# Three loads issued one stage earlier in a one-core transformer layer

**Trace summary.** One profiled execution on the slowest core, in us unless ns is written; L12 is line 12 of the kernel. 1 busy time (PEld: TensorE's weight loads), 2 busy tenths in 40 slices (PEclk: granted clock), 3 DMA queues, 4 the chain that ended last, 5 costly groups with the idle time before them and its releaser, 6 DMA issues. The chain is left out here.

```text
span 1973.1 us, 33919 instructions
## 1 busy us (share of the span) xinstructions
PE 1778.9 (90%) x14404; PEld 1219.4 (62%) x14404; DVE 704.7 (36%) x1455; ACT 546.2 (28%) x1034; POOL 194.8 (10%) x158
## 2 busy tenths in 40 slices
PE   7898998999997997899999999998994899999980
PEld 3366566666683456566666666663553788788860
DVE  2435445363442052877883111111114111111116
ACT  3324243332423011776773111100110111111112
POOL 0012011021010030000001211110000100100003
PEclk9999999999897999899999999998995899999995
DMA  7000010100003143000000110104006699999926
GB/s 299 17 33 3 1 37 2 36 2 2 3 3 112 43 106 108 23 1 2 1 1 33 54 43 32 53 0 195 32 33 273 227 358 354 364 352 356 353 105 266
DMA packets 44620, 213.00 MB, mean 108 GB/s; under 512 B 6228, under 2 KB 12756, under 8 KB 34516
## 3 DMA queue, kind: packets, MB, share of 16 engines
q1 hardware_dynamic: 32980, 169.30, 23.8%
q0 software_dynamic: 6912, 25.17, 3.5%
q10 hardware_dynamic: 4608, 16.78, 2.1%
HBM read 172.43 MB, written 33.03 MB: 104 GB/s over the span
## 5 line engine op out<-in xcount | busy, mean ns | idle before, releaser
L2029 PEld LDWEIGHTS ps_exp<-xT,w 128*128 128x128 f32 x2048 | 236.2, 194 | 16.2 <-issue 16.2
L2029 PE MATMUL ps_exp<-xT,w 128*128 128x128 f32 x2048 | 236.5, 277 | 1.0 <-DVE xT L2060 1.0
L335 PE MATMUL ps_recur<-hT,wr 128*128 128x512 f32 x384 | 185.9, 622 | 12.2 <-DVE bk L873 9.6
L335 PEld LDWEIGHTS ps_recur<-hT,wr 128*128 128x128 f32 x384 | 69.9, 195 | 87.4 <-issue 83.5
L1130 PE MATMUL ps_proj<-hT,wslot_p 128*128 128x512 f32 x256 | 112.0, 601 | 12.3 <-DMA wslot_p<-in_w_tiles 12.3
L1715 PE MATMUL ps_out<-wout,mT 128*128 128x512 f32 x256 | 114.2, 606 | 7.9 <-DMA wout<-in_w_out 7.9
L2037 PE MATMUL ps_exp<-w,hid_e 128*128 128x512 f32 x256 | 118.4, 605 | 2.8 <-DVE hid_e L2064 0.9
L1660 DVE TENSOR_TENSOR sg<-ps_merge,sg 128x1024 f32<-128x1024 f32 x16 | 19.6, 1225 | 228.6 <-ACT sg L1631 228.6
L1130 PEld LDWEIGHTS ps_proj<-hT,wslot_p 128*128 128x128 f32 x256 | 49.3, 193 | 75.0 <-issue 74.7
L1427 ACT ACTIVATE prob<-prob,nmin 128x640 f32<-128x640 f32 (+7 forms) x128 | 93.1, 731 | 7.3 <-DVE nmin L1482 5.9
L2064 DVE TENSOR_TENSOR hid_e<-ps_exp,sil 128x256 f32<-128x256 f32 x32 | 13.6, 425 | 221.6 <-ACT sil L2047 221.6
(11 more groups left out here) (312 smaller groups left out, 2814.0 us busy)
## 6 DMA issues: line engine op xcount, KB each, us to landing
w<-in_w SPq DMA_DIRECT2D x32, 2048.0 KB, 11.1
w<-in_w SPq DMA_DIRECT2D x32, 1024.0 KB, 13.7
y_rows<-y ACTq DMA_DIRECT2D x32, 512.0 KB, 10.9
wg<-in_w_tiles SPq DMA_DIRECT2D x8, 1024.0 KB, 4.8
y_rows<-zeros_n SPq DMA_DIRECT2D x15, 512.0 KB, 14.2
wr<-in_w_tiles SPq DMA_DIRECT2D x4, 1536.0 KB, 6.9
hT<-in_xT SPq DMA_DIRECT2D x8, 512.0 KB, 7.1
wslot_p<-in_w_tiles SPq DMA_DIRECT2D x8, 512.0 KB, 3.7
```

The source lines that it names most:

```text
L335: ins = nc.tensor.matmul(ps[:, 6 + h, :], m.wr[:, t, k * P:(k + 1) * P], m.hT[:, k, half(h)], start=(k == 0), stop=(k == KT - 1))
L2029: ins = nc.tensor.matmul(ps[:, 2 + s, f * P:(f + 1) * P], w13[ws][:, c, f * P:(f + 1) * P], xT[s][:, c, :], start=(c == 0), stop=(c == KT ...
```

**Old kernel.**

| what | value |
|---|---|
| time, median of 3 runs | 1975.93 us (1974.32 to 1976.76) |
| the profiled execution's own time | 1974.93 us |
| its span | 1973.1 us |
| mean granted TensorE clock | 0.938 of full speed |
| TensorE (PE) busy | 1778.9 us (90%) |
| VectorE (DVE) busy | 704.7 us (36%) |
| ScalarE (ACT) busy | 546.2 us (28%) |
| GpSimd (POOL) busy | 194.8 us (10%) |
| PE idle ahead of projection's first matmul | 12.28 us |
| PE idle ahead of attention's first 64x128 scores | 7.68 us |
| PE idle ahead of output's first matmul | 7.90 us |

**Reference program.**

```python
h = rms_norm(x, g_mix[l])
p = h @ w_in[l]                                   # q, keys, values, gates, the recurrent mixer's inputs
q = rope(hd(q, N_HEADS_A), positions)             # (kc, ksl, kwn likewise)
k_c = compress(kc, ...); v_c = compress(vc, ...)
o_a = nsa_mixer(q, k_c, v_c, ksl, vsl, kwn, vwn, nsa_g.reshape(bsz, s, N_HEADS_A, 3))   # masked attention, 3 branches
o_b = rwkv7_mixer(p_rwkv, ...)                    # chunked recurrence
merged = jax.nn.sigmoid(gate_a) * (o_a @ w_proj_a[l]) + jax.nn.sigmoid(gate_b) * (o_b @ w_proj_b[l])
x = x + merged @ w_out[l]
h2 = rms_norm(x, g_ffn[l])
x = x + hier_moe(h2, ...)
return rms_norm(x, g_final)
```

**Patch.** The first two of projection's weight tiles are loaded on the queue of recur, into the first two slots of `wr`, once the last of recur's projections (`raw_done` at 24) is done; projection takes `wr` as its slots. The mask tables get buffers that live through project and attend, and are loaded at the end of project's queue. `hT` moves to a longer-lived place; merge loads `w_out` into it once `h_low` says that its eight tiles are split, ahead of the reloads of its own weights; output loads only `x` and its small tables at its start. Merge's gate weights take the first two slots of `wr` too.

```diff
@@ stage_recur, sync
                 sy.wait_ge(g_done, 2 * q)
                 sy.dma_start(lora[:, 1, :], g.lora[:, 2 * q + 1, :]).then_inc(g_in, 16)
+            sy.wait_ge(raw_done, 6 * PAIRS)
+            for s in range(2):
+                sy.dma_start(m.wr[:, s, :], g.w_tiles[:, T_QKV + s, :]).then_inc(m.wp_in[s], 16)
@@ stage_project
-        wslot = sb("wslot_p", [P, 2, KT * P])
+        wslot = m.wr
-        w_in = [sem(f"w_in_p{s}") for s in range(2)]
+        w_in = m.wp_in
@@ stage_project, sync
             sy.dma_start(pos[:], g.pos).then_inc(small_in, 16)
-            for s in range(2):
-                sy.dma_start(wslot[:, s, :], g.w_tiles[:, T_QKV + s, :]).then_inc(w_in[s], 16)
...
                 sy.dma_start(cw1[:, :, f * P:(f + 1) * P], g.cmp_w1[1][:, :, f * P:(f + 1) * P]).then_inc(cw1_v[f], 16)
+            for dst, src in ((m.bias_cmp[:], g.bias_cmp), (m.bias[:], g.bias), (m.bias_win[:], g.bias_win)):
+                sy.dma_start(dst, src).then_inc(m.bias_in, 16)
@@ stage_attend, sync and vector
-            sy.dma_start(bias[:], g.bias).then_inc(const_in, 16)
-            sy.dma_start(bias_win[:], g.bias_win).then_inc(const_in, 16)
-            sy.dma_start(bias_cmp[:], g.bias_cmp).then_inc(const_in, 16)
...
-            dve.wait_ge(const_in, 48)
+            dve.wait_ge(m.bias_in, 48)
@@ stage_merge, sync
             sy.wait_ge(w_low, 2)
             load_gates(sy, g, m, 1)
+            sy.wait_ge(h_low, KT)
+            for k in range(KT):
+                sy.dma_start(m.hT[:, k, :], g.w_out[:, k, :]).then_inc(m.wout_in[k], 16)
             with nc.sync.Fori(1, TURNS) as i:
@@ stage_output
-        wout = sb("wout", [P, KT, D])
+        wout = m.hT
-        w_in = [sem(f"w_in_o{k}") for k in range(KT)]
+        w_in = m.wout_in
@@ stage_output, sync
-            for k in range(KT):
-                sy.dma_start(wout[:, k, :], g.w_out[:, k, :]).then_inc(w_in[k], 16)
-                if k < 2:
-                    sy.dma_start(m.x2[:, k, :], g.x[k * P:(k + 1) * P, :]).then_inc(x_in[k], 16)
+            for t in range(2):
+                sy.dma_start(m.x2[:, t, :], g.x[t * P:(t + 1) * P, :]).then_inc(x_in[t], 16)
@@ program
+            m.hT = sb(late, "hT", [P, KT, S], side="right")
...
-                m.hT = sb(mixers, "hT", [P, KT, S])
                 m.bmT = sb(mixers, "bmT", [P, PAIRS, S])
+                m.wr = sb(mixers, "wr", [P, 3, KT * P])
...
-                m.wg = sb(mixers, "wg", [P, 2, KT * P])
+                m.wg = m.wr[:, 0:2, :]
```

More of the change, by code:

```diff
@@ L1302, in stage_attend @@
         ps_o = psum("ps_o", [P, HALF])
-        bias = sb("bias", [P, S])
-        bias_win = sb("bias_win", [P, (WIN_TILES + 1) * P])
-        bias_cmp = sb("bias_cmp", [P, TT, N_CMP])
+        bias, bias_win, bias_cmp = m.bias, m.bias_win, m.bias_cmp
         prob = sb("prob", [P, P_SLOTS, 2, S])
@@ L1313, in stage_attend @@
         stat_c = sb("stat_c", [P, 3, 2, TT])
-        const_in, padded, gated = sem("const_in_t"), sem("padded"), sem("gated_t")
+        padded = sem("padded")
         scored, evicted, exp_done, scaled, turned, pt_out, weighed, o_out = (
@@ L1533, in load_gates @@
 def load_gates(sy, g, m, f):
-    sy.dma_start(m.wg[:], g.w_tiles[:, bass.ds(2 * f + T_GATE, 2), :]).then_inc(m.wg_in, 16)
+    sy.dma_start(m.wg, g.w_tiles[:, bass.ds(2 * f + T_GATE, 2), :]).then_inc(m.wg_in, 16)
 def stage_merge(nc, g, m):
@@ L2263, in program @@
         with ExitStack() as late:
+            m.hT = sb(late, "hT", [P, KT, S], side="right")
+            m.wp_in = [nc.alloc_semaphore(f"wp_in{s}") for s in range(2)]
+            m.wout_in = [nc.alloc_semaphore(f"wout_in{k}") for k in range(KT)]
+            m.bias_in = nc.alloc_semaphore("bias_in")
             with ExitStack() as mixers:
-                m.hT = sb(mixers, "hT", [P, KT, S])
                 m.bmT = sb(mixers, "bmT", [P, PAIRS, S])
+                m.wr = sb(mixers, "wr", [P, 3, KT * P])
                 with ExitStack() as ctx:
@@ L2269, in program @@
                     m.mu_lo = sb(ctx, "mu_lo", [P, 2])
-                    m.wr = sb(ctx, "wr", [P, 3, KT * P])
                     m.wr_in = nc.alloc_semaphore("wr_in")
@@ L2284, in program @@
                     m.vcmp = sb(ctx, "vcmp", [P, 2, HD])
+                    m.bias = sb(ctx, "bias", [P, S])
+                    m.bias_win = sb(ctx, "bias_win", [P, (WIN_TILES + 1) * P])
+                    m.bias_cmp = sb(ctx, "bias_cmp", [P, TT, N_CMP])
                     stage_project(nc, g, m)
```

**Predicted.** The prediction took TensorE's standstill at stage starts, awaiting loads issued behind the barrier, to set the time where the change acts. Gains of 5.2 + 3.2 + 3.5 + 0.5 = 12.4 us took 1975.9 to 1963.5 us, range 1959.5 to 1967.0.

**After the run.** Run time went down by 0.54%.

| what | before | after |
|---|---|---|
| time, median (lowest to highest) | 1975.75 us (1974.32 to 1976.76, 6 runs) | 1966.59 us (1959.45 to 1966.91, 6 runs) |
| ratio, 95% interval | | 0.9946 [0.9933, 0.9958] |
| profiled execution's own time | 1974.93 us | 1965.49 us |
| its span | 1973.1 us | 1963.7 us |
| mean granted TensorE clock | 0.938 | 0.939 |

The kernel became faster by 9.2 us, or 0.5%; the interval of the ratio stands for 8.3 to 13.2 us, its middle for 10.7 us. TensorE is as busy as before (1780.8 and 1778.9 us); what went is idle time.

The account below looks back on a forecast made before the run.

Parts of the forecast that it names:

- the three waits: At the starts of project, attend and output: waits for loads issued behind the barrier, all on the path; gain 11.9 us.
- The main cause: At stage starts: TensorE stands still until a load lands that could only be issued behind the barrier.
- Project, forecast 5.2 us: Project's start: with weights in SBUF the first matmul starts near 611.1 instead of 616.27; later sine tables cost nothing; 5.2 us.
- Attend, forecast 3.2 us: Attend's start: with masks already there, VectorE follows the first scores at 784.05 instead of starting at 787.27; about 3.2 us.
- Output, forecast 3.5 us: Output's start: with w_out present the first matmul need not wait from 1337.71 to 1341.33; about 3.5 us.
- The clock at output's start: Output's first 5.9 us: a shorter gap keeps the clock up, gaining up to 2.9 us; chance one in three, 0.5 us counted.
- w_out in merge: Merge's load queue: 4 MB of w_out ahead of the reloads, 10 us of queue, covered by the reloads' slack; counted as nothing.
- The way to a slower kernel: Merge: w_out holds up reloads by 10 us and the clock drops for 3 us, ending near 1977 us; slower: 0.01.

**Why the forecast was near, and which of its terms were off.**

The forecast was 1963.5 us with a range of 1959.5 to 1967.0; the measured median is 1966.59 us, inside the range but 0.4 us from its upper end, with a gain of 9.2 us where 12.4 us were expected. As one kernel's executions spread over 10 us, part of this nearness is luck. Stage by stage, the three waits gave 10.6 us where 11.9 us were forecast for them. Matmuls are counted here by the profile's records, two for an fp32 matmul of the kernel's text.

**The main cause holds.** The gain is the removal of three waits for loads that could only be issued behind a stage's barrier. With all three groups of loads back at their old places, in the new buffers, the kernel took 0.9992 [0.9977, 1.0006] of the time before, and project and merge were as long as before within 0.1 us, so no gain of placement or of shared buffers is seen. The lengths of the stages give each group's worth: 3.5 us in project (171.07 to 167.59), 3.4 us in attend (265.94 to 262.59), 3.7 us in output (154.49 to 150.76), 10.6 us together. With one group put back alone its own stage was longer by 3.4, 3.8 and 3.7 us, and merge took 289.66 to 289.70 us throughout. The whole times of these three kernels (1967.18, 1966.61 and 1965.74 us) do not show rises of that size over 1966.59 us; their intervals are some 5 to 7 us wide. The worth of each group thus rests on the stages of one profile a kernel. With all groups back, attend took 268.49 us and output 153.17 us, so the same loads can be worth 5.9 us in attend and 2.4 us in output.

**Project, forecast 5.2 us, measured 3.5 us.** This is the term that was mis-sized. The forecast let the first matmul come 0.15 us behind the stage's opening and TensorE then work through the stage at no further cost. The first matmul came 0.56 us behind the opening, where it had been 5.33 us, so 4.8 us were won and not 5.2. Then 1.3 us went again: the first 256 matmuls took 112.70 us in place of 112.01 us and the 64 of the second compression (the matmuls that condense values into `vcmp`) 9.63 us in place of 9.01 us. Both groups lie on stretches at half the granted clock. At project's start the clock was at 0.50 over 5.2 us of matmuls, where before the change it was at 0.53 over 4.0 us; around the second compression the clock was 0.62 over 9 us in the changed kernel, 0.81 before. With the later start the clock had come back after fewer matmuls, and 1.4 us less at half clock is the 0.7 us of the first group. The loss is no fixed price: with the masks alone put back, and the weights as early, the first 256 matmuls took 112.39 us, the 64 took 9.01 us, and project 166.66 us. In a kernel with four matmuls of its text added at recur's end (and 14 at merge's), the 64 matmuls took 7.38 us at a clock of 1.00 and project 165.30 us, while attend, whose first 32 matmuls took 3.04 in place of 2.00 us, took 264.15 in place of 262.59 us. What sets where the low stretches fall within a stage stays open.

**Attend, forecast 3.2 us, measured 3.4 us.** VectorE's first instruction moved from 5.26 to 1.92 us into the stage, and all of it stayed. The forecast had VectorE follow the first scores; what ended its wait was GpSimd's memset of `prob_c` (1.80 us long from the stage's opening), and the first scores were done 2.04 us into the stage, so the number is nearly the same. How late the last mask lands varies: with the masks alone put back the wait ended 5.9 us into the stage, and with all loads put back 7.2 us.

**Output, forecast 3.5 us, measured 3.7 us.** As forecast, the stage's first matmul starts with the stage (0.04 us behind its opening, before 3.72 us), and the 3.7 us are there at route's start.

**The clock at output's start, forecast with one chance in three and 0.5 us, measured 0.** The gap ahead of output's first matmul did shrink from 7.9 to 4.2 us, but the clock still fell: the first 5.9 us ran at 0.50, as they had at 0.51 before. Fourteen matmuls whose results are not used, placed at merge's end so that the gap was 1.06 us, kept it at 1.00, and output took 147.87 in place of 150.76 us: the 2.9 us of the forecast are real, but the change itself does not reach them. The Trainium skill, "TensorE: Matmul & The Clock Gate", section "What's actually happening", puts it that the throttled state is the default and activity releases it. The trace agrees: behind 4.2 us without a matmul the first 5.9 us of matmuls had a clock of 0.50 and the 10 us after them 0.99, and with the gap filled to 1.06 us the clock was 1.00 from the first.

**w_out in merge, forecast nothing, measured nothing.** Merge took 289.70 us with the 4 MB on its queue, 289.66 us before and 289.66 us with `w_out` alone put back; the eight loads were issued 14.7 us into the stage and the next reload 26.2 us into it, as in the kernel before. The way to a slower kernel that the forecast named (10 us of held-up reloads) did not occur.

**What is left.** The three stages sum to 10.6 us and the median moved 9.2 us; the interval of the ratio, 8.3 to 13.2 us, holds both. In the profiled executions the last stage, combine, took 46.0 us after and 44.7 us before; in the six experiments it took 45.0 to 45.6 us. In the changed kernel's profile VectorE waited 1.10 us there for a store of the result. That this belongs to the change was neither shown nor excluded.

**What to carry to other kernels.**

Where a stage ends in a barrier, the idle time between its first instruction and the first one that waits for a load is the worth of loading ahead, if a buffer is free by then; take it from the stage's opening, not from the whole idle stretch (12.28 us of idle held only 4.8 us to win). To judge changes of some 3 us in a kernel whose executions spread over 10 us, compare the stages from mark to mark, and in more than one profile: here merge, without a low clock on its matmuls, repeated within 0.04 us, but output with late loads differed by 1.3 us and attend with late loads by 2.5 us between profiles. Before counting on a shorter gap to keep TensorE's clock up, look at how long the gap that is left will be: ahead of output 4.2 us did not do here, and 1.06 us did.

**What the runs showed of the hardware that was not expected.**

How much of the same work runs at a low clock differs from execution to execution. Two profiled executions with the same code up to project's start reached it at 610.68 us (the changed kernel) and 607.57 us (the one with `w_out` put back), and over all eight profiles this mark ran from 607.57 to 613.56 us. The tables by stretches show the clock as the difference; first of the changed kernel, then of the run with `w_out` put back:

```profile
0.00:610.60 610.60, 557.04 (x7504) 366.51 (x7504) 269.95 (x385) 210.45 (x309) 76.81 (x52) 0.94 0.10 37
100.00:250.00 150.00, 143.59 (x1918) 94.18 (x1917) 68.26 (x95) 46.65 (x72) 24.33 (x14) 0.95 0.04 12
250.00:300.00 50.00, 49.03 (x788) 36.23 (x785) 25.59 (x34) 21.85 (x37) 8.86 (x6) 1.00 0.10 36
```

```profile
0.00:607.50 607.50, 553.07 (x7504) 362.15 (x7504) 269.78 (x385) 210.47 (x309) 76.86 (x52) 0.95 0.10 37
100.00:250.00 150.00, 143.22 (x1940) 94.20 (x1939) 69.44 (x97) 47.25 (x73) 24.34 (x14) 0.98 0.05 15
250.00:300.00 50.00, 49.03 (x765) 35.41 (x764) 24.46 (x31) 21.49 (x36) 8.88 (x6) 0.97 0.07 29
```

For the same 7,504 matmuls TensorE was busy 557.04 us in one and 553.07 us in the other, and project began 3.1 us apart. The low stretches do not fall alike: from 100 to 250 us the clock was 0.95 against 0.98, from 250 to 300 us 1.00 against 0.97. In the seven profiles with the same matmuls up to project, this busy time ran from 553.07 to 561.05 us, and the earliest and the latest start of project belong to the least and the greatest of it. Merge, where no such stretch lay on the matmuls, kept to 289.66 to 289.70 us in all eight.

In two places the clock fell in an idle stretch of 4.1 to 4.2 us (ahead of output, and ahead of project with the added matmuls). It was not low behind one of 1.06 us (output with merge's tail filled) or of 1.50 us (merge's start, in every run). Between these no length decides by itself: the idle stretch between project's two compressions was 2.06 us both in the changed kernel, where the clock was 0.62 over 761 to 770 us, and in the kernel with matmuls added to recur, where it was 1.00. The granted clock had its two levels, 1.2 and 2.4 GHz, at output's start: 7 or 14 records of the 128x512 fp32 matmuls in the same 5.9 us.
